# Finer landing pieces for the first activations and weights at the opening of a two-block transformer kernel

## What was changed

x and unit 0 land in pieces of 1, 1, 2 and 4 chunks. Unit 1 lands in two transfers, and the rounding of its first half waits for the first alone. ACT and DVE split unit 0 in five steps of 1, 1, 2, 2 and 2 chunks. Chunk 1 of x is turned into a free half of the bank `wk[:, 2]`, and chunk 0 signals by itself. Pair 1 is turned ahead of the products of chunk 1, pair 2 ahead of those of chunk 2, pair 3 ahead of those of chunk 4. One matmul on zeros stands after the first pair, where there were three and two.

```diff
+LANDING = ((0, 1), (1, 2), (2, 4), (4, 8))
+OPENING = ((0, 1), (1, 2), (2, 4), (4, 6), (6, 8))
...
-        def turned_chunk(c):
+        def turned_chunk(c, n=1):
+            if n == 0 and c == 1:
+                return wk[:, 2, T:2 * T]
             return acc[:, c // 2, (c % 2) * T:(c % 2 + 1) * T]
...
-                    for p in range(4):
-                        sp.dma_start(k_n(raw[:, 0], DC)[:, 2 * p:2 * p + 2], c1[:, 2 * p:2 * p + 2, 0:UC]) \
+                    for p, (c0, c_end) in enumerate(LANDING):
+                        sp.dma_start(k_n(raw[:, 0], DC)[:, c0:c_end], c1[:, c0:c_end, 0:UC]) \
                             .then_inc(raw_in[0] if p == 3 else first_in[p], 16)
...
-                unit(base + 1, c3[:, :, 0:UC], DC)
+                if base == U_FFN1:
+                    for j in range(2):
+                        sp.dma_start(k_n(raw[:, 1], DC)[:, 4 * j:4 * j + 4], c3[:, 4 * j:4 * j + 4, 0:UC]) \
+                            .then_inc(raw_in[1] if j else second_in, 16)
...
-            for p in range(4):
-                cols = slice(p * UC, (p + 1) * UC)
+            for p, (c0, c_end) in enumerate(LANDING):
+                cols = slice(c0 * P, c_end * P)
                 act.dma_start(x[:, :, cols], a["x"][0].rearrange("(t p) n -> p t n", p=P)[:, :, cols]) \
                     .then_inc(x_in[p], 16)
...
-                if c % 2 == 0:
+                if n == 0 and c == 0:
+                    act.wait_ge(first_turned, 1)
+                elif c % 2 == 0 or (n == 0 and c == 1):
                     act.wait_ge(turned, BANKS * n + c // 2 + 1)
...
             def hi_piece(p):
-                act.wait_ge(raw_in[0] if p == 3 else first_in[p], 16)
+                c0, c_end = OPENING[p]
+                act.wait_ge(raw_in[0] if p > 2 else first_in[p], 16)
...
             def hi_half(j):
-                act.wait_ge(raw_in[1], 16)
+                act.wait_ge(raw_in[1] if j else second_in, 16)
...
-                dve.wait_ge(xh_ready, DC * n + c // 2 * 2 + 2)
+                dve.wait_ge(xh_ready, 1 if n == 0 and c == 0 else DC * n + c // 2 * 2 + 2)
...
+                        if n == 0 and c == 0 and tt:
+                            mm.then_inc(first_turned, 1)
+                            pe.wait_ge(x_in[1], 16)
+                            pe.wait_ge(gain_ready, 1)
...
                 turn_pair(0, 0)
-                keep_warm(3)
-                pe.wait_ge(x_in[1], 16)
-                turn_pair(0, 1)
-                keep_warm(2)
+                keep_warm(1)
                 for c in range(DC):
-                    if c in (1, 3):
-                        pe.wait_ge(x_in[c // 2 + 2], 16)
-                        turn_pair(0, c // 2 + 2)
-                    pe.wait_ge(lo_first if c < 6 else lo_done, c // 2 + 1 if c < 6 else 1)
+                    if c in (1, 2, 4):
+                        pe.wait_ge(x_in[2 if c == 1 else 3], 16)
+                        turn_pair(0, (1, 2, 4).index(c) + 1)
+                    pe.wait_ge(lo_first if c < 6 else lo_done, (1, 2, 3, 3, 4, 4, 1, 1)[c])
                     pe.wait_ge(xl_ready, c + 1)
                     for t in range(2):
                         mm = split_chunk(wh, wl, c, t, wk[:, t])
```

More of the change, by code:

```diff
@@ L258, in build @@
             sem(n) for n in ("hi_first", "lo_first", "hi_second", "lo_second"))
-        diag_zero, diag_in = sem("diag_zero"), sem("diag_in")
+        diag_zero, diag_in, first_turned = sem("diag_zero"), sem("diag_in"), sem("first_turned")
+        second_in = sem("second_in")
         gain_turned, gain_ready, bias_cmp_out = sem("gain_turned"), sem("gain_ready"), sem("bias_cmp_out")
@@ L366, in ffn @@
                     unit(base, c1[:, :, 0:UC], DC)
-                unit(base + 1, c3[:, :, 0:UC], DC)
+                if base == U_FFN1:
+                    for j in range(2):
+                        sp.dma_start(k_n(raw[:, 1], DC)[:, 4 * j:4 * j + 4], c3[:, 4 * j:4 * j + 4, 0:UC]) \
+                            .then_inc(raw_in[1] if j else second_in, 16)
+                else:
+                    unit(base + 1, c3[:, :, 0:UC], DC)
                 unit(base + 2, c1[:, :, UC:2 * UC], DC)
@@ L442, in square @@
                 else:
-                    act.wait_ge(x_in[b // 2 * 2], 16)
-                    act.wait_ge(x_in[b // 2 * 2 + 1], 16)
+                    for p in ((3,) if b // 2 else (0, 1, 2)):
+                        act.wait_ge(x_in[p], 16)
                 dump = work[:, b] if n else sqf[:, 512 * b:512 * (b + 1)]
@@ L449, in x_hi @@
             def x_hi(c, n, gain):
-                if c % 2 == 0:
+                if n == 0 and c == 0:
+                    act.wait_ge(first_turned, 1)
+                elif c % 2 == 0 or (n == 0 and c == 1):
                     act.wait_ge(turned, BANKS * n + c // 2 + 1)
-                nc.scalar.activation(xh[:, c], turned_chunk(c), ACT.Copy, scale=vec[:, gain + c:gain + c + 1]) \
+                nc.scalar.activation(xh[:, c], turned_chunk(c, n), ACT.Copy, scale=vec[:, gain + c:gain + c + 1]) \
                     .then_inc(xh_ready, 1)
             def hi_piece(p):
-                act.wait_ge(raw_in[0] if p == 3 else first_in[p], 16)
-                nc.scalar.activation(k_n(w_hi[:, 0], DC)[:, 2 * p:2 * p + 2], k_n(raw[:, 0], DC)[:, 2 * p:2 * p + 2],
-                                     ACT.Copy).then_inc(hi_done if p == 3 else hi_first, 1)
+                c0, c_end = OPENING[p]
+                act.wait_ge(raw_in[0] if p > 2 else first_in[p], 16)
+                nc.scalar.activation(k_n(w_hi[:, 0], DC)[:, c0:c_end], k_n(raw[:, 0], DC)[:, c0:c_end],
+                                     ACT.Copy).then_inc(hi_done if p == 4 else hi_first, 1)
             def hi_half(j):
-                act.wait_ge(raw_in[1], 16)
+                act.wait_ge(raw_in[1] if j else second_in, 16)
                 cols = slice(j * UNIT // 2, (j + 1) * UNIT // 2)
@@ L539, in vectors @@
                     .then_inc(vec_ready, 1)
-            for p in range(4):
+            for p, (c0, c_end) in enumerate(OPENING):
                 hi_piece(p)
@@ L544, in _ @@
                     act.wait_ge(gain_ready, 1)
-                x_hi(2 * p, 0, V_FFN1)
-                x_hi(2 * p + 1, 0, V_FFN1)
+                for c in range(c0, c_end):
+                    x_hi(c, 0, V_FFN1)
             hi_half(0)
@@ L884, in x_lo @@
             def x_lo(c, n, gain):
-                dve.wait_ge(xh_ready, DC * n + c // 2 * 2 + 2)
-                nc.vector.scalar_tensor_tensor(out=xl[:, c], in0=turned_chunk(c), scalar=vec[:, gain + c:gain + c + 1],
+                dve.wait_ge(xh_ready, 1 if n == 0 and c == 0 else DC * n + c // 2 * 2 + 2)
+                nc.vector.scalar_tensor_tensor(out=xl[:, c], in0=turned_chunk(c, n), scalar=vec[:, gain + c:gain + c + 1],
                                                in1=xh[:, c].bitcast(F32), op0=ALU.mult, op1=ALU.subtract) \
@@ L1042, in _ @@
             nc.vector.tensor_copy(vec[:, 0:DC], wk[:, 2, 0:DC]).then_inc(gain_ready, 1)
-            for p in range(4):
-                dve.wait_ge(hi_done if p == 3 else hi_first, 1 if p == 3 else p + 1)
-                cols = slice(512 * p, 512 * (p + 1))
+            for p, (c0, c_end) in enumerate(OPENING):
+                dve.wait_ge(hi_done if p == 4 else hi_first, 1 if p == 4 else p + 1)
+                cols = slice(UC * c0, UC * c_end)
                 nc.vector.tensor_tensor(w_lo[:, 0, cols], raw[:, 0, cols], w_hi[:, 0, cols].bitcast(F32), ALU.subtract) \
-                    .then_inc(lo_done if p == 3 else lo_first, 1)
-                x_lo(2 * p, 0, V_FFN1)
-                x_lo(2 * p + 1, 0, V_FFN1)
+                    .then_inc(lo_done if p == 4 else lo_first, 1)
+                for c in range(c0, c_end):
+                    x_lo(c, 0, V_FFN1)
             for j in range(2):
@@ L1512, in turn_pair @@
                     for tt in range(2):
-                        mm = nc.tensor.transpose(turned_chunk(c)[:, tt * P:(tt + 1) * P],
+                        mm = nc.tensor.transpose(turned_chunk(c, n)[:, tt * P:(tt + 1) * P],
                                                  x[:, tt, c * P:(c + 1) * P], ident)
+                        if n == 0 and c == 0 and tt:
+                            mm.then_inc(first_turned, 1)
+                            pe.wait_ge(x_in[1], 16)
+                            pe.wait_ge(gain_ready, 1)
                         if n and c == 4 and tt == 0:
```

## The program it belongs to

```python
def rmsnorm(x, gain):
    y = xf * lax.rsqrt(jnp.mean(xf * xf, axis=-1, keepdims=True) + EPS)
    return (y * gain.astype(jnp.float32)).astype(x.dtype)

def swiglu(x, w1, w3, w2):
    return (jax.nn.silu(x @ w1) * (x @ w3)) @ w2

h = h + 0.5 * swiglu(rmsnorm(h, ffn1_norm), ffn1_w1, ffn1_w3, ffn1_w2)   # D_FF = 2816
# then mixer 1, swiglu 2, and block 2 (attention, convolved feed-forward), rmsnorm
```

## Baseline

| what | value |
|---|---|
| median of 3 runs | 888.93 us (888.19 to 889.01) |
| the profiled execution's own time | 889.29 us |
| its span in the profile | 887.5 us |
| PE busy | 872.3 us (98%) |
| DVE busy | 633.8 us (71%) |
| ACT busy | 438.0 us (49%) |
| mean granted TensorE clock | 0.995 |
| mean DMA rate over the span | 176 GB/s |

### Profiler output for the unedited kernel

One profiled execution on the slowest core, in us unless ns is written; L12 is line 12 of the kernel. 1 busy time (PEld: TensorE's weight loads), 2 busy tenths in 40 slices (PEclk: granted clock), 3 DMA queues, 4 the chain that ended last, 5 costly groups with the idle time before them and its releaser, 6 DMA issues.

```text
span 887.5 us, 14217 instructions
## 1 busy us (share of the span) xinstructions
PE 872.3 (98%) x5559; PEld 779.5 (88%) x5559; DVE 633.8 (71%) x803; ACT 438.0 (49%) x551; POOL 65.8 (7%) x57
## 2 busy tenths in 40 slices
PE   8999999999999999999999999999999999999995
PEld 5888888889998888888888989898998999999994
DVE  5776765768667686766766867666776898778876
ACT  6544444445333544444445545566434555455552
POOL 1100000014231300000003001100002100000000
PEclk9999999999999999999999999999999999999998
DMA  8875555546543477665556644434635455555531
GB/s 255 292 236 189 182 196 189 176 155 202 178 143 101 141 247 246 212 213 189 182 183 154 162 130 111 147 108 113 240 143 188 145 191 188 189 189 189 176 131 47
DMA packets 118305, 156.43 MB, mean 176 GB/s; under 512 B 4189, under 2 KB 104077, under 8 KB 118141
## 3 DMA queue, kind: packets, MB, share of 16 engines
q1 hardware_dynamic: 115964, 150.19, 52.6%
q0 software_dynamic: 1200, 4.68, 1.5%
q10 hardware_dynamic: 1104, 1.05, 0.4%
HBM read 154.84 MB, written 1.07 MB: 176 GB/s over the span
## 4 chain that ended last, share of the span: by engine, by line
PE 93%; DVE 3%; DMA 2%; ACT 1%; SPq 0%; issue 0%; DVEq 0%; ACTq 0%
PE wk L1481 32%; PE acc L1591 25%; PE wk L1506 18%; PE wk L1504 9%; PE wk L1841 1%; DMA raw<-in_ffn_w 1%; PE acc L1813 1%; PE acc L1826 1%; DVE w_lo L864 1%; DMA raw<-in_w_in 1%; PE acc L1513 1%; PE acc L1816 1%; PE acc L1712 0%; DVE work L1425 0%; PE acc L1481 0%; DVE mhl L1280 0%
## 5 line engine op out<-in xcount | busy, mean ns | idle before, releaser
L1481 PE MATMUL wk<-xhl,w_hi 128*128 128x256 f32 x1472 | 272.4, 287 | 0.1
L1506 PE MATMUL wk<-xhl,w_hi 128*128 128x512 f32 x704 | 250.4, 399 | 0.0
L881 DVE TENSOR_TENSOR w_lo<-raw,w_hi 128x2048 fp32r<-128x2048 f32 x83 | 190.1, 2290 | 80.4 <-ACT w_hi L436 80.1
L1481 PEld LDWEIGHTS wk<-xhl,w_hi 128*128 128x128 f32 x1472 | 230.3, 192 | 4.1 <-issue 2.9
L1481 PE MATMUL wk<-xhl,w_lo 128*128 128x256 f32 x736 | 208.1, 283 | 0.0
L1504 PE MATMUL wk<-xhl,w_lo 128*128 128x256 f32 x704 | 199.0, 283 | 0.6 <-DVE w_lo L1053 0.6
L436 ACT ACTIVATE w_hi<-raw 128x2048 fp32r<-128x2048 f32 x83 | 157.9, 1904 | 26.9 <-PE wk L1481 26.9
L1506 PEld LDWEIGHTS wk<-xhl,w_hi 128*128 128x128 f32 x704 | 132.9, 189 | 32.0
L1591 PE MATMUL acc<-w_hi,hhl 128*128 128x512 f32 x480 | 153.3, 390 | 0.0
L1481 PEld LDWEIGHTS wk<-xhl,w_lo 128*128 128x128 f32 x736 | 140.9, 191 | 0.0
L429 ACT ACTIVATE w_hi<-raw 128x2048 fp32r<-128x2048 f32 x56 | 106.4, 1909 | 66.1 <-PE wk L1481 47.7
(11 more groups left out here) (255 smaller groups left out, 952.5 us busy)
## 6 DMA issues: line engine op xcount, KB each, us to landing
raw<-in_ffn_w SPq DMA_DIRECT2D x65, 1024.0 KB, 5.2
raw<-in_w_in SPq DMA_DIRECT2D x26, 1024.0 KB, 6.6
raw<-in_w_ffn_in SPq DMA_DIRECT2D x22, 1024.0 KB, 5.0
raw<-in_w_ffn_out SPq DMA_DIRECT2D x11, 1024.0 KB, 4.8
raw<-in_w_out SPq DMA_DIRECT2D x8, 1024.0 KB, 4.8
arena<-bias_scratch POOLq DMA_DIRECT2D x4, 512.0 KB, 6.2
raw<-in_cmp_w_k SPq DMA_DIRECT2D x2, 1024.0 KB, 5.4
raw<-in_cmp_w_v SPq DMA_DIRECT2D x2, 1024.0 KB, 5.3
```

The source lines that it names most:

```text
L881: nc.vector.tensor_tensor(w_lo[:, s], raw[:, s], w_hi[:, s].bitcast(F32), ALU.subtract) \
L1481: mm = nc.tensor.matmul(dst, w, v, start=start and n == 0, stop=stop and n == len(pairs) - 1, skip_group_check=True)
L1506: return nc.tensor.matmul(bank, wh[:, c, cols], xhl[:, c].rearrange("p n t -> p (n t)"), start=False, stop=c == DC - 1, skip_group_check=True)
```

## On the chip

New time over old: 1.0015, so close to no change.

The changed kernel took 889.9 us (median of 14 runs, 888.54 to 891.88) beside 888.4 us for the kernel before (14 runs, 887.45 to 889.62): a ratio of 1.0015, 95% interval 1.0008 to 1.0022, so about 1.3 us slower. The prediction was 888.8 us, a hair faster. The profiled execution took 890.28 us, with a span of 888.5 us.

The account below looks back on a forecast made before the run. PE was busy for 98% of the span, so only its waits in the transfer-bound opening could be won; with the head start spent waiting for x, 0.1 to 0.2 us off 888.93 gave 888.8 us, range 887.4 to 890.5.

Parts of the forecast that it names:

- Chunk 0 starts about a microsecond earlier: Opening: chunk 0 starts before 8.44 us, by perhaps a microsecond, as x and weights for one chunk are half as much.
- The head start is spent waiting for x: Opening: chunk 2 now stands behind the last piece of x, before needed only for chunk 3; 0.1 to 0.2 us left.
- The last piece of x lands at 10.4 us: Opening, ahead of chunk 2: landing taken as 10.4 us, from between 9.57 and 11.4 us in the kernel before.
- From there to the end of unit 0 it is 5.1 us: PE after x's last piece: pair turned (0.4), six chunks at 0.69 (4.1), another pair (0.4), last ends: 15.5 us.
- the sum: PE's opening added up from x's last piece at 10.4 us through turned pairs and six chunks to 15.5 us, as before.
- ScalarE gets to unit 1 near 13.6 us, TensorE at 16.0: Start of unit 1: ACT comes after chunk 7's high part, near 13.6; with 1.07 and 1.24 us, PE starts at 16.0.
- The clock: Opening ahead of chunk 2: PE idling up to 2 us could halve the clock, ending at 890.8 us; slower 0.13.
- The rival: Opening: fewer matmuls on zeros idle PE up to 2 us ahead of chunk 2, clock halves, 890.8 us; chance 0.13.

## Review

### Why the prediction was wrong

The change was forecast to take 0.1 us off 888.93 us; measured beside each other it made the kernel about 1.3 us slower (889.9 us against 888.4, ratio 1.0015, 1.0008 to 1.0022). The main cause is the large last pieces: the products of chunk 2, and all behind them, now stand behind one 512 KB piece of x, for which TensorE idles 1.46 us, and ScalarE waits almost as long for the last 512 KB of the first weights (1.32 us, until 10.97). That costs in two ways. The second weight unit starts later, and a half-clock stretch, which the kernel before had in about half of its runs, came in 24 of 26, by the mean granted clock of the runs. With both pieces split in two, and the rest of the change kept, the kernel took 889.02 us beside 888.93 (ratio 1.0005, 0.9996 to 1.0013), both of these waits were gone, and 6 of 11 runs had a mean clock as of runs without the stretch. By the medians two thirds of the loss were gone. Which of the two pieces weighs more wasn't tried, and it isn't explained why, among the runs at a mean clock of 0.996 or more, this kernel still took 888.96 us where the kernel before took 887.90.

- *Chunk 0 starts about a microsecond earlier.* Right: 7.16 instead of 8.44 us.
- *The head start is spent waiting for x.* Right in kind: TensorE idled 1.46 us ahead of pair 2.
- *The last piece of x lands at 10.4 us.* This is the first step that failed. It was usable at 10.92 us in the first trace of the changed kernel, and near 12.0 and at 11.62 us in two other executions with the same landing. The bytes of x flowed as before (by 10 us its queue had moved 1.04 of its 1.05 MB in both traces, and after 10.5 us nothing), but before, TensorE needed only the third piece at 9.57 us, and nobody waited for the fourth. The Trainium skill, in "DMA: Bandwidth & Descriptors", section "Why a DMA increments its semaphore by 16 and not by 1", states that only the full count says that all data of a transfer has landed; by that rule a piece of 4 chunks releases nothing until its last part is in, and the wait of 1.46 us with most of the bytes there agrees.
- *From there to the end of unit 0 it is 5.1 us.* It was 5.7 us, by two errors of 0.3 us each. A chunk was taken at 0.69 us, though the five chunks that the sum cites took 3.72 us, which is 0.74 each, and 0.74 was measured. And the sum put nothing for chunk 6 waiting on ScalarE and VectorE, which now get pair 3 only after the products of chunks 2 and 3 (0.48 us of waiting on ScalarE and 0.36 on VectorE, which made 0.30 on TensorE). With both pairs turned at once the stretch up to unit 1 shrank from 5.72 to 5.14 us.
- *ScalarE gets to unit 1 near 13.6 us, TensorE at 16.0.* It was 14.18 and 16.64 us, by the errors above. The forecast also left out that ScalarE has to wait for the last piece of the first weights. Two transfers for unit 1 brought nothing in these traces, as ScalarE wasn't free when they landed. That part wasn't tried alone.
- *The clock.* The rival said that with fewer matmuls on zeros TensorE idles ahead of chunk 2 and the clock falls to half, which ends at 890.8 us. That the idle time costs clock was right, and its chance of 0.13 was too small; the matmuls on zeros were not the reason, and of the two traces only one had the fall in the opening, ahead of chunk 1. What the sum itself missed is that the half-clock stretch of the kernel before, taken as a fixture, was a matter of chance: 32 of its 58 runs had a mean granted clock of 0.996 or more (near 887.8 us), the others less (near 889.1). With the change 2 of 26 had, and with both last pairs turned at once, which leaves a wait of 1.64 us for x, 2 of 11. With TensorE's two waits filled with ten matmuls on zeros it was 7 of 12, and with fewer such matmuls in the kernel before, and its old landing, also 7 of 12. So the share goes with TensorE's waits, above all that for the last piece of x (with it split, 6 of 11), and not with the count of these matmuls. How idle time before 11 us brings on a stretch at 26 us, where it lay in the first trace, no run shows. The Trainium skill, in "TensorE: Matmul & The Clock Gate", section "What's actually happening", ties the clock to how busy the array has been of late. The traces agree in part: in one the clock fell to half right behind a wait of 2.22 us, but in others at 24.8 and 26.4 us with TensorE's records busy throughout.

The sum from the runs: among those with less than 0.996 the changed kernel's median lies 0.8 us above that of the kernel before (889.9 to 889.1), and its share of such runs rose from 26 of 58 to 24 of 26, which at 1.3 us each is 0.6 us. Together 1.4 us, beside 1.3 measured. The 0.8 us are accounted for only in part. The first trace shows 0.46 as the later start of unit 1 and 0.57 more at 628 us, behind a weight unit that landed later. A second trace of the same program was level with the kernel before at 29.5 us, though unit 1 had started at 17.72 us, and lost 0.5 us after 614 us. What delays that weight unit, and whether the change does, stays open.

### What to carry to other kernels

A small first piece of a stream starts the work earlier (1.28 us here), but gains nothing if the last piece grows by it: a piece frees nothing until it has landed whole, and the work in program order ahead of its wait should be all that doesn't need it. Look at the last piece of every stream that the same chunks need, here x and the weights. Work that others wait for (here the turning of pair 3) belongs as early as its data allows. When a difference of 0.1 to 0.2% is in question, look at the mean clock of many runs: a trace or two can't show how often a half-clock stretch comes.

### What the runs showed of the hardware

- The runs of one unchanged program fell into two groups, near 887.8 and near 889.1 us, told apart by the mean granted clock (0.996 and more, or less). A stretch at half clock of 3.4 us in the first 30 us made the difference: the four traces below 0.996 hold one, the four others none.
- That stretch came in the kernel before at 24.8 us, while PE's records are busy throughout, but with small matmuls, most of them of 32 columns; and in the repeat of the changed kernel at 8.5 us, behind a wait of 2.22 us.
- The landing of the same transfer differed by more than 1 us between executions: x's second piece came at 6.70 and 7.84 us, its last at 10.92 and about 12.0.
- The last piece of x was usable at 10.92 us in the first trace of the changed kernel, though its queue moved nothing after 10.5 us.
- Matmuls at the very start ran at half clock (0.63 us instead of 0.40 for 512 columns, at 9 us in the kernel with fewer matmuls on zeros) though the column of the granted clock says 1.00 there: there the durations tell the clock and that column doesn't.
